# Memory values ahead of memory keys in the opening of a two-layer encoder kernel

## What was changed

The values are computed first, in four parts: tile 0 with feature blocks 0 to 3 of the weights, as soon as that tile alone is transposed; then the second tile's transposes, tile 1 with the same half of the weights, and both tiles with the other half. The row of scales follows, then the keys' first half, the transposes of x, and the keys' second half. Loads are issued in that order, and the identity is loaded without the block of ones. The matmul on zeros that stood between the memory's transposes and the first product is gone. What follows is the diff, cut to its core.

```diff
-NBANK = {0: (0, 2), 1: (4, 6), 2: (4, 6), 4: (6, 4)}
+NBANK = {0: (0, 4), 1: (4, 6), 2: (4, 6), 4: (6, 4)}
-KB, VB, ... = (0, 3), (1, 3), ...
+KB, VB, ... = (0, 3), (3, 3), ...
 sync:
             for a in range(TT):
+                k = slice(4 * a, 4 * a + 4)
                 sp.dma_start(mem_tokens[:, a, :], mem[0, a * P:(a + 1) * P, :])...
+                sp.dma_start(kvw[0][:, k, 256:512], rows(w_mem_kv[0], 256, 512)[:, k, :]).then_inc(ring_in[(8, 0)[a]], 16)
...
-            for half in range(2):
-                k = slice(4 * half, 4 * half + 4)
-                sp.dma_start(kvw[0][:, k, 0:256], rows(w_mem_kv[0], 0, 256)[:, k, :]).then_inc(ring_in[(8, 0)[half]], 16)
-            sp.dma_start(kvw[0][:, :, 256:512], rows(w_mem_kv[0], 256, 512)).then_inc(s_memv, 16)
+            sp.dma_start(kvw[0][:, :, 0:256], rows(w_mem_kv[0], 0, 256)).then_inc(s_memk, 16)
 mem_k:
                 if l == 0:
-                    arrived(landed_kv0[0])
+                    pe.wait_ge(s_memk, 16)
...
-                for k0 in (0, 4):
-                    if l == 0 and k0 == 4:
-                        arrived(landed_kv0[1])
-                        pe.wait_ge(n_hTa, TT)
-                    for m in range(MPAIR):
-                        for k in range(k0, k0 + 4):
...
-                t.then_inc(kv_mm, 1)
+                for m in range(MPAIR):
+                    if l == 0 and m == 1:
+                        transposes(1, xs)
+                    for k in range(KC):
...
+                t.then_inc((ring_used, kv_mm)[l], 1)
 mem_v:
                 if l == 0:
+                    w = kvw[0][:, :, 256:512]
+                    for k0 in (0, 4):
+                        arrived(landed_v0[k0 // 4])
+                        for a in range(TT):
+                            if k0 == 0 and a == 1:
+                                pe.wait_ge(ring_in[9], 16)
+                                transpose_tile(0, mem_tokens, 1, NBANK[0][1])
+                            pe.wait_ge(n_hT if k0 == 0 else n_hTa, a + 1)
+                            for k in range(k0, k0 + 4):
+                                t = pe.matmul(ps[:, VB[0], a * 256:a * 256 + 256], memT[:, k, a * P:(a + 1) * P], w[:, k, :], ...)
+                    t.then_inc(kv_mm, 1)
+                    pe.wait_ge(s_gate, 16)
                     for a in range(TT):
                         pe.wait_ge(s_diag0, a + 1)
-                        t = pe.matmul(ps[:, 3, a * P:(a + 1) * P], ones, diag0[:, a, :], start=True, stop=True)
+                        t = pe.matmul(ps[:, 2, a * P:(a + 1) * P], ones, diag0[:, a, :], start=True, stop=True)
                     t.then_inc(s_rbc0, 1)
+                    return
 tensor:
             pe.wait_ge(s_cst, 16)
-            for a in range(TT):
-                pe.wait_ge((s_mem, ring_in[9])[a], 16)
-                transpose_tile(0, mem_tokens, a, NBANK[0][a])
-            pe.matmul(ps[:, 7, 0:256], zeros[:, 0:P], zeros[:, 0:256], start=True, stop=True)
-            pe.wait_ge(n_hT, TT)
+            pe.wait_ge(s_mem, 16)
+            transpose_tile(0, mem_tokens, 0, NBANK[0][0])
+            mem_v(0)
             mem_k(0)
-            mem_v(0)
             pe.wait_ge(n_hT, TT * 2)
             arrived(landed_mq)
+            pe.wait_ge(s_rbc0, 2)
 scalar:
-            act_e.dma_start(cst[:, 0:256], consts[:, 0:256]).then_inc(s_cst, 16)
+            act_e.dma_start(cst[:, 0:128], consts[:, 0:128]).then_inc(s_cst, 16)
             act_e.dma_start(gcol[:, 0, :], mem_norm...).then_inc(s_gain, 16)
+            act_e.dma_start(cst[:, 128:256], consts[:, 128:256]).then_inc(s_gate, 16)
...
 copy_kv:
-                    act_e.wait_ge(ring_used, 1)
+                    act_e.wait_ge(kv_mm, 1)
 vector (the columns(1, ...) calls behind it, which write hT0, are as before):
-            dve.wait_ge(kv_mm, 1)
+            dve.wait_ge(ring_used, 1)
             dve.wait_ge(s_rbc0, 2)
             V.tensor_tensor(kTm0, ps[:, KB[0], :]...
             for a in range(TT):
                 columns(1, a, hT0)
```

More of the change, by code:

```diff
@@ L52 @@
 C_END = 648
-NBANK = {0: (0, 2), 1: (4, 6), 2: (4, 6), 4: (6, 4)}
+NBANK = {0: (0, 4), 1: (4, 6), 2: (4, 6), 4: (6, 4)}
 SEAM = ((4, 6), (2, 3))
-KB, VB, WOB, OB, KSTB = (0, 3), (1, 3), ((0, 2), (4, 2)), (2, 0), (0, 1, 7, 6)
+KB, VB, WOB, OB, KSTB = (0, 3), (3, 3), ((0, 2), (4, 2)), (2, 0), (0, 1, 7, 6)
 LGB, POSB, CNTB = (4, 6), (5, 7), 2
@@ L236, in build @@
         s_cst2 = sem("further_constants_in")
-        s_memv = sem("memory_v_weights_in")
+        s_memk = sem("memory_k_weights_in")
         s_gup0 = sem("gup_zeroed")
-        s_gate = sem("gate_weights_in")
+        s_gate = sem("ones_then_gate_weights_in")
         s_scrap = sem("scrap_written")
@@ L380, in build @@
         landed_k1 = (ring_in[EXTRA], count[EXTRA])
-        landed_kv0 = [(ring_in[8], 16), (ring_in[0], 16)]
+        landed_v0 = [(ring_in[8], 16), (ring_in[0], 16)]
         landed_v, landed_mq = (ring_in[1], 16), (ring_in[2], 16)
@@ L708, in mem_k @@
                     pe.wait_ge(s_memT, 1)
-                for k0 in (0, 4):
-                    if l == 0 and k0 == 4:
-                        arrived(landed_kv0[1])
-                        pe.wait_ge(n_hTa, TT)
-                    for m in range(MPAIR):
-                        for k in range(k0, k0 + 4):
-                            t = pe.matmul(ps[:, KB[l], m * T:(m + 1) * T], w[:, k, m * P:(m + 1) * P], memT[:, k, :],
-                                          start=(m, k) == (0, 0), stop=(m, k) == (MPAIR - 1, KC - 1))
@@ L717, in mem_k @@
-                t.then_inc(kv_mm, 1)
+                for m in range(MPAIR):
+                    if l == 0 and m == 1:
+                        transposes(1, xs)
+                    for k in range(KC):
+                        t = pe.matmul(ps[:, KB[l], m * T:(m + 1) * T], w[:, k, m * P:(m + 1) * P], memT[:, k, :],
+                                      start=k == 0, stop=k == KC - 1)
+                t.then_inc((ring_used, kv_mm)[l], 1)
             def mem_v(l):
-                w = kvw[0][:, :, 256:512] if l == 0 else kvw[1]
@@ L722, in mem_v @@
                 if l == 0:
+                    w = kvw[0][:, :, 256:512]
[7 more added lines that the diff above has]
+                            for k in range(k0, k0 + 4):
+                                t = pe.matmul(ps[:, VB[0], a * 256:a * 256 + 256], memT[:, k, a * P:(a + 1) * P], w[:, k, :],
+                                              start=(a, k) == (0, 0), stop=(a, k) == (TT - 1, KC - 1))
@@ L731, in mem_v @@
+                w = kvw[1]
+                slot, there = main[0].fill(0, KV_AT * FILLS)
+                pe.wait_ge(ring_in[slot], there)
                 for a in range(TT):
-                    if l == 0 and a == 1:
-                        transposes(1, xs)
                     for k in range(KC):
@@ L1142, in _ @@
             pe.wait_ge(r_cp, 1)
-            pe.wait_ge(s_gate, GATE_UPS)
+            pe.wait_ge(s_gate, 16 + GATE_UPS)
             for d in range(2):
@@ L1350, in copy_kv @@
                     act_e.wait_ge(s_rbc0, 1)
-                    nc.scalar.copy(rbc0, ps[:, 3, 0:T]).then_inc(s_rbc0, 1)
-                    act_e.wait_ge(ring_used, 1)
+                    nc.scalar.copy(rbc0, ps[:, 2, 0:T]).then_inc(s_rbc0, 1)
+                    act_e.wait_ge(kv_mm, 1)
                     for a in range(TT):
```

## The computation

```python
def reference(x, mem, ...):
    mem_n = rms_norm(mem, mem_norm)
    for i in range(2):
        h = rms_norm(x, norm_mix[i])
        mkv = mem_n @ w_mem_kv[i]            # 256 columns of keys, 256 of values
        u = h @ w_in                         # layer 0: q, k, v, and mq, the queries into the memory
        mix = neighbourhood_attention(q, k, v, rpb)      # layer 1: gated linear attention
        att = memory_attention(mq, mkv)
        x = x + concat([mix, att]) @ w_out[i]
        x = x + hierarchical_moe(rms_norm(x, norm_ffn[i]), ...)   # 32 experts, all weights read
    return rms_norm(x, final_norm)
```

## Baseline

| what | before |
|---|---|
| median of three runs | 1164.28 us (1162.44 to 1165.71) |
| span of the profiled execution | 1161.1 us |
| TensorE busy | 871.2 us, 75% of the span |
| VectorE busy | 223.3 us, 19% |
| ScalarE busy | 182.8 us, 16% |
| chain that ended last | PE 54%, DMA 42%, all else 4% |
| DMA's busy share, 0 to 32 us | 0.78 in the first 8 us, 1.05 to 1.08 after |
| PE busy, 8 to 130 us | 120.9 of 122 us |

### Profiler output for the unedited kernel

One profiled execution on the slowest core, in us unless ns is written; L12 is line 12 of the kernel. 1 busy time (PEld: TensorE's weight loads), 2 busy tenths in 40 slices (PEclk: granted clock), 3 DMA queues, 4 the chain that ended last, 5 costly groups with the idle time before them and its releaser, 6 DMA issues.

```text
span 1161.1 us, 11701 instructions
## 1 busy us (share of the span) xinstructions
PE 871.2 (75%) x5138; PEld 411.4 (35%) x5138; DVE 223.3 (19%) x423; ACT 182.8 (16%) x388; POOL 18.6 (2%) x15
## 2 busy tenths in 40 slices
PE   9999998683957475656999999976565656565676
PEld 7678554221412121212358665322121222121222
DVE  2234341110101010100115553311010101001012
ACT  3233211010100000000035521100000000000002
POOL 1300000000000000000000000000000000000000
PEclk9999999896988887777999999988787888787899
DMA  9986699999999999999999748999999999999997
GB/s 340 253 272 255 259 352 427 427 428 420 427 428 426 428 428 427 428 427 428 411 289 325 277 149 317 413 428 428 427 429 427 428 428 427 429 427 428 427 420 267
DMA packets 93979, 443.54 MB, mean 382 GB/s; under 512 B 36193, under 2 KB 57057, under 8 KB 71138
## 3 DMA queue, kind: packets, MB, share of 16 engines
q1 hardware_dynamic: 93088, 441.99, 94.5%
q10 hardware_dynamic: 834, 0.72, 0.2%
HBM read 441.64 MB, written 1.05 MB: 381 GB/s over the span
## 4 chain that ended last, share of the span: by engine, by line
PE 54%; DMA 42%; issue 1%; ACT 1%; DVE 1%; SPq 0%; DVEq 0%
DMA ring<-in_moe_w 41%; PE ps L887 15%; PE ps L891 8%; PE ps L742 5%; PE ps L1069 4%; PE ps L788 3%; PE ps L860 2%; PE ps L873 2%; PE ps L1155 2%; PE ps L795 2%; PE ps L715 1%; PE ps L1121 1%; PE ps L774 1%; PE ps L755 1%; PE ps L688 1%
## 5 line engine op out<-in xcount | busy, mean ns | idle before, releaser
L887 PE MATMUL ps<-ring,work 128*32 128x512 f32 x2032 | 271.2, 658 | 137.3 <-DMA ring<-in_moe_w 130.9
L891 PE MATMUL ps<-ring,work 128*32 128x512 f32 (+1 forms) x1088 | 141.3, 679 | 107.3 <-DMA ring<-in_moe_w 104.6
L887 PEld LDWEIGHTS ps<-ring,work 128*32 128x32 f32 x2032 | 81.5, 120 | 314.4 <-issue 314.0
L891 PEld LDWEIGHTS ps<-ring,work 128*32 128x32 f32 x1088 | 40.2, 127 | 197.1 <-issue 190.9
L1846 DVE TENSOR_TENSOR xres<-xres,ps 128x512 f32<-128x512 f32 (+1 forms) x68 | 44.5, 656 | 281.9 <-PE ps L860 281.9
L873 PE MATMUL ps<-xs,work 128*128 128x512 f32 x112 | 55.1, 639 | 11.3 <-issue 8.9
L860 PE MATMUL ps<-work 128*128 128x512 f32 (+1 forms) x136 | 59.7, 580 | 1.6 <-ACT work L1433 1.6
L1837 DVE TENSOR_TENSOR work<-work,ps 128x512 f32<-128x512 f32 x16 | 11.0, 688 | 232.1 <-PE ps L887 232.0
L742 PE MATMUL ps<-ring 128*128 128x384 f32 x160 | 53.4, 490 | 0.0
L1445 ACT COPY work<-ps 128x512 f32<-128x512 f32 x28 | 16.4, 585 | 217.3 <-PE ps L891 217.3
L1424 ACT COPY work<-ps 128x256 f32<-128x256 f32 x16 | 5.9, 372 | 247.3 <-PE ps L923 247.3
(11 more groups left out here) (259 smaller groups left out, 698.4 us busy)
## 6 DMA issues: line engine op xcount, KB each, us to landing
ring<-in_moe_w SPq DMA_DIRECT2D x183, 2048.0 KB, 31.0
ring<-in_moe_w SPq DMA_DIRECT2D x12, 1024.0 KB, 9.9
ring<-in_w_out SPq DMA_DIRECT2D x4, 2048.0 KB, 16.8
ring<-in_na_w_in SPq DMA_DIRECT2D x7, 1024.0 KB, 11.8
ring<-in_gla_w_in SPq DMA_DIRECT2D x3, 1536.0 KB, 11.3
ring<-in_moe_w SPq DMA_DIRECT2D x8, 512.0 KB, 11.1
ring<-in_na_w_in SPq DMA_DIRECT2D x1, 3072.0 KB, 19.5
ring<-in_na_rpb SPq DMA_DIRECT2D x12, 192.0 KB, 5.7
```

The lines of the kernel that those rows point to most:

```text
L887: return pe.matmul(ps[32 * e:32 * e + 32, 4 + m, :], xsel[:, k, 32 * e:32 * e + 32], w, start=k == 0, stop=k == KC - 1, tile_position=(0, ...
L891: return pe.matmul(ps[32 * e:32 * e + 32, bank, 0:w.shape[-1]], actT[:, j, 32 * e:32 * e + 32], w, start=j == 0, stop=j == 3, tile_positio ...
```

## Measured

New time over old: 1.0058, so slower.

The changed kernel takes 1171.02 us (median of five runs, 1169.8 to 1172.05) against 1163.73 us (1162.44 to 1165.71) for the kernel before in as many runs: 7.3 us more, ratio 1.0058 with a 95% interval of 1.0047 to 1.0069. It is slower.

The account below looks back on a forecast made before the run. TensorE was taken to bound the opening, a shift of MQ reaching the end nearly whole; 0.5 us for the opening plus 3.1 us of waiting on VectorE made 3.6 us, so 1167.7 us, range 1164.8 to 1170.3.

Parts of the forecast that it names:

- The direction and the stall: Between K's last matmul and MQ: VectorE scales keys, writes hT0 while TensorE waits 3.1 us; slower by over 0.3%, chance 0.50.
- The opening: From the first transposes to the keys' end: K ends at about 25.7 us, 0.5 us later than MQ began before.
- the load of the norm's gains: At the front: the gains perhaps held VectorE until 7.31 us before, so V begins near 8.0 us, not 8.84 us.
- an earlier identity: At the kernel's start: the identity arriving earlier may return a few tenths of a microsecond.
- the sum of 0.5 + 3.1 = 3.6 us: Up to MQ: the opening's 0.5 us and the 3.1 us of VectorE's work with TensorE idle make the whole loss.
- The step by which a shift passes through the attention: From MQ onward: the chain stays on TensorE through the attention, so a shift of MQ reaches the end nearly whole.
- the idle time of the DMA engines: During the attention: the expert loads' ring, its engines partly idle, takes up the rest; with earlier identity and gains, about 1164 us.

## Afterwards

### Why the prediction was right in its mechanism and too small in its sum

**The main cause.** The changed kernel lost 7.3 us since VectorE, which works in program order, scales the memory's keys ahead of writing hT0, the transposed x, and the keys are now finished directly ahead of the product that needs hT0, the queries into the memory. TensorE stood still for 3.04 us there, and for part of the product behind it its clock was at half. With hT0 written first and all else as changed, the kernel took 1163.92 us, 7.1 us less than 1171.02 us; with that stall alone put into the kernel before, it took 1168.43 us, 5.0 us more than the 1163.41 us measured beside it.

**The direction and the stall: right.** The prediction said that VectorE would hold up the queries by 3.1 us; 3.04 us of idle time were measured. Its time was 1167.7 us, with a chance of 0.50 for a kernel slower by over 0.3%; 1171.02 us were measured.

**The opening: right in size, one reason wrong.** It said that the keys would end at 25.7 us, 0.5 us later than the queries had begun before. They ended at 26.04 us, 0.9 us later, and at 25.46 us and 25.64 us in the kernels with hT0 written first and with the wait filled, which have the same opening. The values of the first tile of memory tokens began at 7.82 us, for which 8.0 us had been said; but all of the values took 7.41 us (1.96 + 5.45), where 6.9 us had been put in. The prediction also suspected that the load of the norm's gains had held VectorE until 7.31 us in the kernel before. That isn't borne out: the timeline of before names TensorE's transposes as what ended this wait, and in all three kernels with the new opening VectorE began 0.13 us after the transposes of that tile had ended (at 6.98 us after 6.85 us in the changed kernel, at 6.40 us after 6.27 us with hT0 first). Nor is it shown that an earlier identity returned anything: the first transposes began at 5.29 us and not at 5.62 us, but with the stall alone in the kernel before, where the identity is loaded as before, they began at 5.29 us too. On the whole the new order of the products gained and lost nothing measurable (ratio 1.0005 with hT0 first, interval 0.9994 to 1.0017).

**The step that failed: the sum of 0.5 + 3.1 = 3.6 us.** The prediction added the opening's loss and TensorE's wait and nothing else. It costed the idle time at its length and left out what it does to the work behind it. The queries' product was taken over at its 6.91 us; it took 8.86 us. The granted clock in its stretches was 0.70, 0.50, 0.50 and 0.59, which lacks 0.30 + 0.50 + 0.50 + 0.41 = 1.71 us of full-speed time. The other 0.26 us is also there in the kernel whose wait was filled with matmuls on zeros, where the clock was 1.00 throughout and the product took 7.17 us; the keys in the kernel before, as many matmuls of the same shape behind a wait of 0.35 us, took 7.17 us as well. In these traces it is what such a product takes longer when it can't follow the last one directly. 1.71 + 0.26 makes 1.97 us; 1.95 us were measured. That zeros as work kept the clock up shows that the idle time caused the fall, as nothing else was changed. Over the five profiles, of one execution each, the clock fell at this place in just the two whose gap was left idle.

The Trainium skill (TensorE: Matmul & The Clock Gate, Part 1: The HAM clock gate) says that the engine's clock is halved by default and that activity releases it. These traces agree as far as activity goes: 1.00 in the product behind the filled wait, down to 0.50 in the one behind the same wait left idle. That half is the default, no row here shows: the granted clock reads 1.00 from the start of every profile. What the slow product added, 1.95 us, is two thirds of the gap's own 3.04 us.

**What came after.** With the keys' end 0.9 us later, 3.0 us of idle time and 1.95 us of slow product, the queries ended 5.9 us late. The step by which a shift passes through the attention was right: the chain's piece that began at 175.48 us before began at 181.34 us, still 5.9 us late, so the idle time of the DMA engines up to there absorbed nothing. In the stream of experts the shift wasn't constant. At the first long load of weights in the chain, which began right behind the products that freed its slot, it was 227.12 - 220.63 = 6.5 us, behind layer 0's experts 602.76 - 595.20 = 7.6 us, and at the end of these two executions 1170.3 - 1161.1 = 9.2 us. With hT0 first the same two points lay 1.2 us later and 0.3 us earlier than before, in a kernel as fast as that of before, so differences of this size arise there without the stall. Of the 7.3 us by the medians, 5.9 us are thus accounted for up to the queries' end; the other 1.4 us weren't traced to a cause, and the runs of either kernel lie over 2 us apart.

### What to carry to other kernels

When a product is moved to stand directly ahead of another, look at what each engine does between the two, in program order: work that reads the first product must not stand ahead of work that the second one needs. Here the exchange of two steps on VectorE was worth 7.1 us, and the reordering of TensorE's work nothing measurable. And charge an idle gap on TensorE for more than its length: in these traces about 3 us of standing still cost an estimated 1.7 to 3.0 us more at half the clock (8.86 and 10.14 us for the queries' product, against 7.17 us behind the filled wait), and 3.0 us of matmuls on zeros in the gap saved that part.

### What the runs showed of the hardware that was not expected

The same gap of 3.04 us had different prices. With the changed kernel the granted clock still was 1.00 throughout the gap and fell only when the queries' product had run for about a microsecond (1.00 in the stretch from 29 to 30 us, 0.70 in the next); it read 1.00 again from 34 us on, and the product took 8.86 us. With the stall put into the kernel before, the clock fell inside the gap (0.60 in the stretch from 27 to 28 us) and stayed at 0.50 up to 34 us, and the product took 10.14 us. Both are single executions; how often each happens wasn't tried.

The opening's speed varies as well. The eight transposes of the first tile of memory tokens took 1.57 us in the profile of the changed kernel, 1.08 us with hT0 first and 1.17 us with the wait filled, though nothing ahead of them in the programs differs between the three. This moves the whole opening: the keys ended at 26.04, 25.46 and 25.64 us. The granted clock reads 1.00 there in all three, so its rows don't explain the difference. Nor do they explain the work ahead of it: at the start of the changed kernel two products on 512 columns of zeros took 3.78 us, and in the filled wait three of 512 and one of 256 columns took 3.01 us, both at a clock that reads 1.00.
